# Where the memory tokens' key and value slabs are worked off, and which PSUM banks hold the spatial product

**Profiler page.** The page is one execution under the profiler, slowest core; times in us unless marked ns, Lnnn a source line. Parts: engine busy times, 40 slices in busy tenths (PEclk is TensorE's granted clock), DMA queues, the critical chain, the costliest instruction groups (busy, mean ns, idle before and its releaser), DMA issues.

```text
span 2478.2 us, 34897 instructions; the slowest of 8 cores (2448.6 to 2478.2 us)
## 1 busy us (share of the span) xinstructions
PE 2275.2 (92%) x15390; PEld 1402.1 (57%) x15390; DVE 638.3 (26%) x612; ACT 336.0 (14%) x522; POOL 146.2 (6%) x280
## 2 busy tenths in 40 slices
PE   3989999988999989968898899999999999999994
PEld 2755555555555556645554456666666666666662
DVE  1064333222222221114243621111111111111114
ACT  2520001200011112211111411000100010001110
POOL 0000000000000000012112100000000000000000
PEclk8899999999999999988998999999999999999997
DMA  8533333356555493558867634444444444444423
GB/s 204 121 60 68 61 60 71 60 101 109 90 90 90 90 240 71 97 101 139 143 116 133 108 69 69 68 68 69 68 68 68 68 69 69 68 68 68 68 52 153
DMA packets 50979, 226.32 MB, mean 91 GB/s; under 512 B 6032, under 2 KB 8592, under 8 KB 31760
## 3 DMA queue, kind: packets, MB, share of 16 engines
q0 software_dynamic: 39744, 188.76, 45.5%
q1 hardware_dynamic: 11088, 35.34, 4.3%
HBM read 400.63 MB, written 12.20 MB: 167 GB/s over the span
## 4 chain that ended last, share of the span: by engine, by line
PE 83%; DMA 8%; DVE 5%; issue 2%; ACT 2%; SPq 0%; POOL 0%; DVEq 0%; ACTq 0%; POOLq 0%
PE accA L508 39%; PE accB L508 38%; DMA wbuf<-w_ga 3%; DMA Z<-xT 2%; DMA M<-cv 1%; PE accA L540 1%; PE accB L540 1%; DVE Z L1071 1%; DMA M<-ck 1%; DMA wbuf<-w_mix 1%; DVE BIG L1258 1%; PE accA L735 1%; PE accB L735 0%; DVE BIG L1087 0%; DVE M L1014 0%
## 5 line engine op out<-in xcount | busy, mean ns | idle before, releaser
L508 PE MATMUL accA<-M,wbuf 128*128 128x384 bf16 x2208 | 373.2, 328 | 15.0 <-DMA wbuf<-w_mix 8.8
L508 PE MATMUL accB<-M,wbuf 128*128 128x384 bf16 x2208 | 372.9, 328 | 12.5 <-ACT S L901 10.5
L508 PE MATMUL accA<-BIG,wbuf 128*128 128x384 bf16 (+1 forms) x1920 | 337.9, 336 | 31.1 <-DMA wbuf<-w_ga 25.7
L508 PE MATMUL accA<-Z,wbuf 128*128 128x384 bf16 x1968 | 336.0, 332 | 1.4 <-DVE M L1184 1.4
L508 PE MATMUL accB<-BIG,wbuf 128*128 128x384 bf16 (+1 forms) x1920 | 322.6, 326 | 5.5 <-DVE BIG L1087 5.5
L508 PE MATMUL accB<-Z,wbuf 128*128 128x384 bf16 x1872 | 313.1, 328 | 0.7 <-DVE M L1184 0.7
L508 PEld LDWEIGHTS accA<-M,wbuf 128*128 128x128 bf16 x2208 | 214.2, 98 | 156.0 <-issue 19.7
L508 PEld LDWEIGHTS accB<-M,wbuf 128*128 128x128 bf16 x2208 | 214.1, 98 | 153.3 <-issue 16.6
L508 PEld LDWEIGHTS accA<-BIG,wbuf 128*128 128x128 bf16 x1920 | 191.6, 100 | 169.7 <-issue 50.5
L508 PEld LDWEIGHTS accA<-Z,wbuf 128*128 128x128 bf16 x1968 | 194.9, 99 | 134.2 <-issue 11.9
L508 PEld LDWEIGHTS accB<-BIG,wbuf 128*128 128x128 bf16 x1920 | 187.3, 98 | 132.8 <-issue 6.1
(11 more groups left out here) (203 smaller groups left out, 1204.7 us busy)
## 6 DMA issues: line engine op xcount, KB each, us to landing
wbuf<-w_up POOLq DMA_DIRECT2D x32, 1024.0 KB, 9.4
wbuf<-w_down POOLq DMA_DIRECT2D x32, 1024.0 KB, 9.3
M<-ck POOLq DMA_DIRECT2D x64, 256.0 KB, 10.0
M<-cv POOLq DMA_DIRECT2D x64, 256.0 KB, 9.1
Z<-xT SPq DMA_DIRECT2D x16, 577.0 KB, 6.1
BIG<-xT SPq DMA_DIRECT2D x16, 576.0 KB, 31.1
y<-BIG SPq DMA_DIRECT2D x16, 576.0 KB, 4.7
wbuf<-w_cx POOLq DMA_DIRECT2D x8, 1024.0 KB, 9.5
```

The costliest lines, as they stand in the source:

```text
L508: m = e.matmul(a[:, t, 0:w], lhsT=wb[:, k0 + k, col:col + P], rhs=src[:, k0 + k, t * NW:t * NW + w], start=(k == 0), stop=(k == nk - 1))
```

**Starting point.**

| what | before |
|---|---|
| time, median of 3 runs | 2475.53 us |
| profiled execution: time / span of its slowest core | 2479.72 us / 2478.2 us |
| spans of the 8 cores | 2448.6 to 2478.2 us |
| TensorE matmul busy | 2275.2 us (92%) |
| DVE / ACT busy | 638.3 us (26%) / 336.0 us (14%) |
| granted TensorE clock, mean of that core | 0.960 of full speed |
| TensorE waits for gate slabs (w_ga) | 25.7 us in 6 waits |
| TensorE wait for the first mix slab (w_mix) | 8.8 us |
| a slab's load, issue to landing, median (w_cx) | 9.5 us |

**Task.**

```python
def chunk_spatial_gate(u, v, w_s, b_s):
    ...
    z = jnp.einsum("gts,bcsgd->bctgd", ws, vc) + b_s[:, :L].T[None, None, :, :, None]
    return u * z.reshape(n, t, A_WIDTH)

def mem_kv(mem, g_mem, w_k, w_v):
    mn = rmsnorm(mem, g_mem)
    k = (mn @ w_k).reshape(n, N_MEM, X_HEADS, X_HEAD_DIM)
    v = (mn @ w_v).reshape(n, N_MEM, X_HEADS, X_HEAD_DIM)
    return k, v

def layer(...):
    xn = rmsnorm(x, norm_mix_g)
    u, v, bg, cg, xin, ga, gb = jnp.split(xn @ w_in, IN_SPLITS, axis=-1)
    v = layernorm(v, ln_v_g, ln_v_b)
    y_a = chunk_spatial_gate(u, v, w_spatial, b_spatial)
    conv, conv_state = causal_dwconv(cg * xin, conv_prev, conv_w)
    y_b = bg * conv
    merged = jax.nn.sigmoid(ga) * (y_a @ w_branch_a) + jax.nn.sigmoid(gb) * (y_b @ w_branch_b)
    h = x + merged @ w_mix_out
    h = h + cross_attn(rmsnorm(h, norm_x_g), k_mem, v_mem, w_q, w_x_out)
    h = h + jnp.square(jax.nn.relu(rmsnorm(h, norm_mlp_g) @ w_up)) @ w_down
    return h, v, conv_state
```

**Change tried.** The key slabs stand singly, one in each gate block between GB and BA; the value slabs stand singly behind units of the conv stage. The memory tokens' square sums and their scale are computed in the value stage. Z writes its eight prompt tiles to the two spare banks and no longer takes an accumulator; its short-sequence tile goes to a free column range of U's accumulator. The staging buffer of the K and V outputs is single and lies elsewhere. The first mix product starts before the last two blocks of its input are there.

```diff
-MEM_AFTER = {1: range(0, 3), 2: range(3, 6), 3: range(6, 8), 4: range(8, 10), 5: range(10, 12), 6: range(12, 14),
-             7: range(14, 16)}
+V_AFTER = {"cx1": 0, "bu0": 1, "bu1": 2, "bu2": 3, "bu3": 4, "bu4": 5, "bu5": 6, "bu6": 7}
...
+            if s == 2 and ti < 4:
+                o.append(("ms", ti))
+            if (s, ti) == (2, 7):
+                o.append(("mb",))
     for n in CXBU:
         c = int(n[2])
         o += [("C", c), ("I", c)] if n[:2] == "cx" else [("B", c), ("Z", c), ("U", c)]
+        if n in V_AFTER:
+            o += [("V", V_AFTER[n], 0), ("V", V_AFTER[n], 1)]
     for jj in range(8):
         j = 2 * jj
-        o += [("GA", j), ("GA", j + 1), ("GB", j), ("GB", j + 1)]
+        o += [("GA", j), ("GA", j + 1), ("GB", j), ("GB", j + 1), ("K", j), ("K", j + 1)]
         o += [("BA", j), ("BB", j), ("BA", j + 1), ("BB", j + 1)]
-        if jj == 0:
-            o += [("ms", q) for q in range(4)]
-        if jj == 1:
-            o.append(("mb",))
-        for m in MEM_AFTER.get(jj, ()):
...
+            if (s, ti) in ((1, 5), (1, 7), (2, 1), (2, 3)):
+                o.append(("msq", {(1, 5): 0, (1, 7): 1, (2, 1): 2, (2, 3): 3}[s, ti]))
+            if (s, ti) == (2, 4):
+                o.append(("mrs",))
+    o += [("mbc",), ("lnsq",)] + [("vn", ti) for ti in range(9)]
+    for c in range(8):
+        o += [(n, c) for n in ("cs", "t0", "t0s", "pl", "pss")]
+        if c:
+            o += [("Vb", c - 1, 0), ("Vo", c - 1), ("Vb", c - 1, 1)]
+    o += [("Vb", 7, 0), ("Vo", 7), ("Vb", 7, 1)]
...
+    o += [("mn", q) for q in range(4)] + [("mrc",), ("mdg",)]
...
-                o += tiles(0, 1) + a + tiles(2, 3, 4) + b
+                o += tiles(0, 1) + a + tiles(2, 3) + b + tiles(4)
...
-            o += [(m, c) for m in ("yb", "z01", "z2", "zs", "zr", "ya")]
+            o += [(m, c) for m in ("yb", "z01", "z2", "zr", "zs", "zrs", "ya")]
...
+        o += [("Kb", j), ("Ko", j), ("Kb", j + 1), ("Ko", j + 1)]
...
+        if n in V_AFTER:
+            s = V_AFTER[n]
+            o.append((("V", s), "w_v", s, ("V", s, 1)))
     for jj in range(8):
         o += [(("GA", jj), "w_ga", jj, ("GA", 2 * jj + 1)), (("GB", jj), "w_gb", jj, ("GB", 2 * jj + 1)),
-              (("AB", jj), "w_ab", jj, ("BB", 2 * jj + 1))]
-        for m in MEM_AFTER.get(jj, ()):
-            if m < 8:
-                o.append((("K", m), "w_k", m, ("K", 2 * m + 1)))
-            else:
-                o.append((("V", m - 8), "w_v", m - 8, ("V", m - 8, 1)))
+              (("K", jj), "w_k", jj, ("K", 2 * jj + 1)), (("AB", jj), "w_ab", jj, ("BB", 2 * jj + 1))]
...
-        elif n == "Z":
-            o.append((u, "dve", ("zs", u[1])))
...
-        rbm = S[:, 1412:1668]
-        kst = S[:, 1668:2180].rearrange("p (a n) -> p a n", a=2)
+        kst = Zr[:, 8960:9216]
...
+        rbm = sts[:, :]
...
+            for s in range(8):
+                e.wait_ge(act_op, ACT["Vo", s])
+                e.dma_start(out=mv_o[:, s * 256:(s + 1) * 256], in_=kst).then_inc(kst_out, 16)
...
+            e.wait_ge(pe_unit, PE["GB", 15])
+            for k in range(8):
+                e.dma_start(out=R[:, k, :], in_=xT[k, :, 0:TO]).then_inc(xr_in[k], 16)
+            e.wait_ge(pe_unit, PE["BB", 15])
+            for k in range(8, KC):
+                e.dma_start(out=R[:, k, :], in_=xT[k, :, 0:TO]).then_inc(xr_in[k], 16)
...
+                    if kind == "U":
+                        e.matmul(a[:, 0, NW:NW + P], lhsT=Y[:, u[1], NPR:TO], rhs=WsT[:, 1, u[1] // 2, :], start=True,
+                                 stop=True)
                     linear(a, wb, 0 if kind == "B" else P, X).then_inc(pe_unit, 1)
                 elif kind == "Z":
-                    c = u[1]
-                    a = take_set(u)
+
+                    c = u[1]
                     if c == 0:
                         e.wait_ge(dve_op, DVE["lb", 8])
-                    for ti in range(9):
-                        m = e.matmul(a[:, ti // 3, (ti % 3) * P:(ti % 3 + 1) * P], lhsT=Y[:, c, ti * P:(ti + 1) * P],
-                                     rhs=WsT[:, 0 if ti < 8 else 1, c // 2, :], start=True, stop=True)
+                    e.wait_ge(act_op, ACT["Vb", c, 1])
+                    for ti in range(8):
+                        m = e.matmul(mb[ti // 4][:, (ti % 4) * P:(ti % 4 + 1) * P], lhsT=Y[:, c, ti * P:(ti + 1) * P],
+                                     rhs=WsT[:, 0, c // 2, :], start=True, stop=True)
                     m.then_inc(pe_unit, 1)
...
-                    if n == 0:
-                        e.wait_ge(act_op, ACT["mbc",])
-                        e.wait_ge(dve_op, DVE["mn", 3])
+                    if n < 2:
+                        e.wait_ge(dve_op, DVE["z2", 7])
...
-                        e.wait_ge(act_op, ACT["Vo", s - 1] if mt == 0 else ACT["Vb", s - 1, 1])
+                        e.wait_ge(dve_op, DVE["z01" if mt == 0 else "z2", s - 1])
                     else:
-                        e.wait_ge(dve_op, DVE["Ko", 14 + mt])
+                        e.wait_ge(act_op, ACT["mbc",])
+                        e.wait_ge(dve_op, DVE["mn", 3])
...
                 elif kind == "mix":
                     k = u[1]
+                    a = take_set(u)
+                    wb = slab(("mix", k // 2))
                     if k == 0:
+                        e.wait_ge(dve_op, DVE["mm", 13])
+                        linear(a, wb, 0, M, ks=range(14))
                         e.wait_ge(dve_op, DVE["mm", 15])
-                        e.wait_ge(act_op, ACT["Vb", 7, 1])
-                    a = take_set(u)
-                    wb = slab(("mix", k // 2))
-                    linear(a, wb, (k % 2) * P, M).then_inc(pe_unit, 1)
+                        linear(a, wb, 0, M, ks=range(14, KC)).then_inc(pe_unit, 1)
+                    else:
+                        linear(a, wb, (k % 2) * P, M).then_inc(pe_unit, 1)
...
-                    e.wait_ge(kst_out[s % 2], 16 * (4 + s // 2))
-                    e.activation(out=kst[:, s % 2, :], in_=mb[0][:, 0:256], func=AF.Copy,
+                    if s:
+                        e.wait_ge(kst_out, 16 * s)
+                    e.activation(out=kst, in_=mb[0][:, 0:256], func=AF.Copy,
                                  scale=mrt[:, 0:1]).then_inc(act_op, 1)
...
-                    e.tensor_tensor(out=tz[:, 0:6 * P].rearrange("p (a i t) -> p a i t", a=2, i=3),
-                                    in0=acc_of(("Z", c))[:, 0:2, 0:NW].rearrange("p a (i t) -> p a i t", i=3),
-                                    in1=bspb[:, c // 2, :].unsqueeze(1).unsqueeze(1).to_broadcast([P, 2, 3, P]),
+                    e.tensor_tensor(out=tz[:, 0:4 * P].rearrange("p (i t) -> p i t", i=4),
+                                    in0=mb[0][:, :].rearrange("p (i t) -> p i t", i=4),
+                                    in1=bspb[:, c // 2, :].unsqueeze(1).to_broadcast([P, 4, P]),
...
+                elif kind == "zr":
+                    e.wait_ge(dve_op, DVE["z2", u[1]])
+                    e.tensor_tensor(out=tz[:, 0:NPR], in0=tz[:, 0:NPR], in1=rbc[:, 0:NPR], op=ALU.mult).then_inc(
+                        dve_op, 1)
                 elif kind == "zs":
                     c = u[1]
+                    e.wait_ge(pe_unit, PE["U", c])
                     e.tensor_tensor(out=tz[:, NPR:TO].rearrange("p (b t) -> p b t", t=8),
-                                    in0=acc_of(("Z", c))[:, 2, 2 * P:3 * P].rearrange("p (b t) -> p b t", t=8),
+                                    in0=acc_of(("U", c))[:, 0, NW:NW + P].rearrange("p (b t) -> p b t", t=8),
                                     in1=bspb[:, c // 2, 0:8].unsqueeze(1).to_broadcast([P, 16, 8]),
                                     op=ALU.add).then_inc(dve_op, 1)
-                elif kind == "zr":
+                elif kind == "zrs":
                     e.wait_ge(dve_op, DVE["zs", u[1]])
-                    e.tensor_tensor(out=tz, in0=tz, in1=rbc[:, 0:TO], op=ALU.mult).then_inc(dve_op, 1)
+                    e.tensor_tensor(out=tz[:, NPR:TO], in0=tz[:, NPR:TO], in1=rbc[:, NPR:TO], op=ALU.mult).then_inc(
+                        dve_op, 1)
                 elif kind == "ya":
                     c = u[1]
-                    e.wait_ge(pe_unit, PE["U", c])
-                    e.wait_ge(dve_op, DVE["zr", c])
+                    e.wait_ge(dve_op, DVE["zrs", c])
...
+                    if n % 2 == 0:
+                        e.wait_ge(kst_out, 16 * (8 + n // 2))
```

More of the change, by code:

```diff
@@ L51, in pe_order @@
         o += [("C", c), ("I", c)] if n[:2] == "cx" else [("B", c), ("Z", c), ("U", c)]
+        if n in V_AFTER:
+            o += [("V", V_AFTER[n], 0), ("V", V_AFTER[n], 1)]
     for jj in range(8):
         j = 2 * jj
-        o += [("GA", j), ("GA", j + 1), ("GB", j), ("GB", j + 1)]
+        o += [("GA", j), ("GA", j + 1), ("GB", j), ("GB", j + 1), ("K", j), ("K", j + 1)]
         o += [("BA", j), ("BB", j), ("BA", j + 1), ("BB", j + 1)]
-        if jj == 0:
-            o += [("ms", q) for q in range(4)]
```

(79 more changed lines are left out.)

**After the run.** Change in run time: -2.5%.

The changed kernel takes 2413.88 us, the median of four runs (2413.66 to 2415.1). The kernel before took 2475.0 and 2475.53 us. The ratio is 0.9753, with a 95% interval of 0.973 to 0.9776: 61 us, or 2.5%, less. In the profiled execution the span of the slowest core (core 1 in both) falls from 2478.2 to 2412.5 us, by 65.7 us.

What follows compares the result with a forecast made beforehand. TensorE's own queue, broken by waits for weight slabs, was taken as the bound; 58 + 9.7 + 3.7 = 71 us less, with 6 us taken back, gave 2410 us, range 2390 to 2435 us.

Steps and rivals of the forecast that it cites:

- 6 us taken back: Mix stage: the reload of x has about 15 us less time and the first mix slab travels beside it; 6 us lost.
- The two gains: Gate and conv stages: 58 us of slab waits and lowered clock, plus 9.7 and 3.7 us; together 71 us less.
- the memory tokens' norm: It moves into a stage where DVE and ACT have idle time; the forecast sum gives it no cost.
- The main cause, weights spaced singly: Gate and conv stages: every memory slab between products of 15.8 us per slab gives each load about 19 us.
- The term for the gate stage: Gate stage: 493.9 us against 435.6 us of pure work; nearly all 58 us of slab waits and lowered clock go.
- The term for the conv stage: Conv stage: U's waits for its accumulator go, 5.5 + 4.2 us; a value slab fills 3.7 us of the layer-norm wait.

**Why the prediction was right in the main, and which step of it failed.**

Forecast were 2410 us, within 2390 to 2435, by a sum of 71 us less from two stages and 6 us taken back; 2413.88 us were measured. The two gains came, as 75.5 us on the slowest core, core 1, and by the mechanism named. The step that failed is the cost side: it took back 6 us for the reload of x, which cost nothing, and put the memory tokens' norm and the stages behind the mix at nothing, which cost 3.6 and 5.4 us on that core.

**The main cause, weights spaced singly, was right.** The change is faster because a weight slab's load starts when the slab three places ahead is used up, and a memory slab is used up in 3.5 us while a load takes 8 to 16 us to land (medians by weight). Two or three memory slabs in a row left the next slab too little time; one between large products leaves it about 19 us. The gate stage, less the value products that moved away, went from 466.0 to 404.9 us on the slowest core. With key slabs put back in pairs, and the value slabs and the spatial product left where the change put them, a wait stood behind each of the four pairs and the gate stage grew by 10.8 to 25.7 us. With all sixteen slabs back in the gate stage, but single, there was no wait for a slab at all and the stage was 432.85 us, the 404.90 plus the 27.9 of moved work. So it was not the stage that mattered, but that no two memory slabs stood together.

**The term for the gate stage was right in size: 58 us forecast, 61.1 us measured.** It was the difference between the stage's length and its pure work, and was put down to waits for slabs and a lowered clock behind them. Most of the 3 us between the two is a price in the pure work: a memory slab was put at 3.66 us, its length in the timeline, but adds 3.49. On core 1 the 61.1 us hold 39.7 us of waits for slabs and 13.4 us that the products behind such waits took longer. The prediction overlooked a third part: about 6 us were the memory tokens' norm, which stood in the gate stage before (2.4 us of waits for its squares and scale, 1.7 us of its small products, and 1.7 us of a slow product behind it). It left with the norm and not by the spacing; this was read from the trace and not tried by itself. The rest, some 2 us, was not taken apart.

That the slow products follow from the waits was shown with the key slabs in pairs: on core 0 the branch products behind the gaps took 5.7 to 6.2 us instead of 4.06, the first of them at a granted clock of 0.64 in its stretch; with filler products in the first gap the clock stayed at 1.00, its upper level of 2.4 GHz, and the product took 4.06 us. The Trainium skill, "TensorE: Matmul & The Clock Gate", section "HAM oscillation — how this bites in real kernels", describes the same: a TensorE that waits for DMA between groups of products starts each group at the throttled clock. The trace agrees, with 0.64 behind the wait and 1.00 without it, but not for every wait: behind one of 3.39 us in the kernel before, the product ran at 1.00.

**The term for the conv stage was right.** Forecast were 9.7 us for the waits of the product U for the multiply that freed its accumulator, and 3.7 us from a value slab under the wait for the layer norm; 14.4 us came. With the spatial product put back in the accumulators the conv stage was 11.4 us longer. With no value slab in the conv stage it was 4 us longer than its other work: the wait grew from 3.5 to 7.0 us.

**The 6 us taken back were put in the wrong place.** The step was that the reload of x would crowd the first mix slab and leave the mix stage waiting. There was no wait, and the mix stage became 2.2 us shorter, since its first product no longer ran at a lowered clock. What was given back lay elsewhere. The memory tokens' norm was forecast to be free because ACT and DVE had idle time in the value stage; that stage became 3.6 us longer on core 1 and up to 5.3 us on the others, 2.0 us of it one wait of a small product for its squares on ACT, behind the value tiles' own copies. The first product of the value stage began 2.4 us later behind the load of x, which is within the spread of the cores (67.6 to 73.0 us before, 68.8 to 75.3 after). Cross-attention and MLP took 5.4 us more on core 1. In all 9.9 us were given back instead of 6, and the two stages gave 75.5 instead of 71: that the time came out within 4 us of the forecast is in this part luck.

**What the prediction left out: the waits for the caches in cross-attention.** TensorE's waits there for the loads of the cached keys and values (ck and cv) after the change, first core 0, then core 1:

```profile
PE mb L671 <- DMA M<-ck: 15.7, 9, 4.5
PE mb L706 <- DMA M<-cv: 9.7, 9, 1.4
...
PE mb L706 <- DMA M<-cv: 18.9, 9, 3.7
PE mb L671 <- DMA M<-ck: 17.0, 9, 5.7
```

On core 1 they are 35.9 us, and were 27.3 before the change. The streams of the caches were not touched, and the difference between the cores is not chance. In the four kernels whose gate stage is equally long on all cores (within 0.4 us: the changed kernel, and the changed kernel with the waits behind key pairs filled, with the spatial product back in the accumulators, and with all sixteen slabs single in the gate stage), one core of each two neighbours (0 and 1, 2 and 3, and so on) waits 30.5 to 36.7 us and the other 23.6 to 26.8 us. All sixteen times it is the one that reaches cross-attention later, by 2.8 to 10.9 us, each core's time counted from its own first instruction. In the two kernels with waits for slabs in the gate stage (the kernel before, and the changed kernel with key slabs in pairs) the neighbours come 11.0 to 20.4 us apart, and all eight wait 23.6 to 27.6 us. So a part of what an even gate stage gains is lost again in cross-attention on half of the cores, the slowest among them. With key slabs in pairs it is not: on core 0 the gate stage was 21.6 us longer than after the change, but cross-attention and MLP took 7.2 us less than on core 1 after the change. Why neighbours that come close together wait longer stays open: that their loads collide would fit, but was not tried.

**What to carry to other kernels.**

In a ring of weight buffers, a slab with little work shortens the time that the loads behind it have: count the work between a slab's release and the use of the slab that takes its place, and place light slabs singly among heavy ones. If the idle time of a stage is all waits for loads, its pure work tells the length after such a spreading to a few us, and the slow products behind the gaps are part of what comes back. Look also at what the stages behind will do when all cores reach them close together; here that cost about 5 us. Take the sum on the slowest core, whose waits are the longest: 61 us came back on core 1, and 38 us on core 4, whose gate stage was 471.1 us.

**What the runs showed of the hardware that was not expected.**

Over a middle range of lengths, a wait's length alone did not tell whether the product behind it was slow. The kernel before and the one with key slabs in pairs have 100 waits for slabs over all cores. Behind the 18 shortest, up to 1.97 us, no product was slow; behind the 38 longest, from 3.87 us, every one was; behind the 44 between, 33 were and 11 were not. Before the change, a product behind a wait of 3.39 us ran at a granted clock of 1.00 and took 8.04 us; in the kernel with key slabs in pairs, a half product behind a wait of only 2.48 us took 5.74 us instead of 4.06. In the first case the 18 us before it held a wait of 2.46 us as well, behind which a key product took 5.14 us instead of 3.65, and had a mean clock of 0.91; in the second the 7.2 us before it were dense, at 1.00. The stretches of the kernel before (columns: from and to in us, length, busy us of PE, PEld, DVE, ACT and POOL, granted clock, DMA share, GB/s):

```profile
506.00:524.00 18.00, 12.29 (x96) 9.95 (x96) 4.74 (x11) 0.00 (x0) 1.59 (x4) 0.91 0.90 143
524.00:532.00 8.00, 7.78 (x48) 4.68 (x49) 0.82 (x3) 0.00 (x0) 0.00 (x0) 1.00 1.07 179
```

The same view of the kernel with key slabs in pairs, its second gap on core 0:

```profile
565.00:572.20 7.20, 7.20 (x66) 6.17 (x64) 3.22 (x7) 1.17 (x1) 1.05 (x2) 1.00 0.64 107
574.70:580.30 5.60, 5.60 (x25) 2.95 (x26) 0.00 (x0) 0.00 (x0) 0.00 (x0) 0.70 1.04 225
```

The 1.3 to 2.8 us that a slow first product takes more are therefore, for waits of 2 to 4 us, a cost to expect behind most gaps, not one that can be read from the gap's length.

And a dense stage on all eight cores held the full clock: the gate stage after the change has the same 404.90 us on every core to 0.01 us, with a granted clock of 1.00 on every core over a stretch of 404 us (426 to 830 us), while the same stage with waits spread over 23 us between the cores.
